# Residual load on its own semaphore in setup; preparation's small loads moved from SyncE's to ScalarE's queue

### What is the reference?

```python
def first_block(x, c, ctx, c_ctx, w_ada, b_ada, g_mix, w_in, ...):
    mod = jax.nn.silu(c) @ w_ada[l] + b_ada[l]
    modc = jax.nn.silu(c_ctx) @ w_ada[l] + b_ada[l]
    sh1, sc1, gt1, sh2, sc2, gt2 = jnp.split(mod[:, None, :], 6, axis=-1)
    csh1, csc1, cgt1, csh2, csc2, cgt2 = jnp.split(modc[None, None, :], 6, axis=-1)
    lam = (jnp.exp(jnp.sum(lam_q1[l] * lam_k1[l]))
           - jnp.exp(jnp.sum(lam_q2[l] * lam_k2[l])) + lam_init)
    h = rmsnorm(x, g_mix[l]) * (1.0 + sc1) + sh1
    hc = rmsnorm(xc, g_mix[l]) * (1.0 + csc1) + csh1
    y, y_c = token_mixers(h, hc, w_in[l], w_out[l], sink[l], ...)
    x = x + gt1 * y
    h2 = rmsnorm(x, g_ffn[l]) * (1.0 + sc2) + sh2
    x = x + gt2 * hier_moe(h2, ...)
    return rmsnorm(x, g_final)
```

### What was edited?

In setup the load of the residual counts on a semaphore of its own, `x_loaded`. TensorE's first wait no longer includes it; ScalarE waits for it at the end of its part of the stage, so the stage still ends after the load has landed. In prepare, the 13 small loads and the two bias broadcasts are issued from ScalarE's queue, ahead of its Gelu activations, and the pieces of `w_ada` are the first thing that SyncE's queue issues. No computation is changed.

```diff
@@ setup
-        loaded, silued, modded, turned, drained = (s.sem(x) for x in ("loaded", "silued", "modded", "turned", "drained"))
+        loaded, x_loaded, silued, modded, turned, drained = (
+            s.sem(x) for x in ("loaded", "x_loaded", "silued", "modded", "turned", "drained"))
...
             act.dma_start(core.ident, t["ident"]).then_inc(loaded, 16)
-            act.dma_start(core.x[:], t["x"][0].rearrange("(b p) d -> p b d", p=P)).then_inc(loaded, 16)
+            act.dma_start(core.x[:], t["x"][0].rearrange("(b p) d -> p b d", p=P)).then_inc(x_loaded, 16)
             act.wait_ge(turned, 1)
             for i in range(2):
                 nc.scalar.activation(core.silu_c[:, :, i], PS[:, 6, KT * i:KT * (i + 1)], ACT.Silu).then_inc(silued, 1)
             for i in range(4):
                 ada.copy_row(act, i, i, i)
+            act.wait_ge(x_loaded, 16)
 
         @s.block.tensor
         def _(pe):
-            pe.wait_ge(loaded, 16 * (len(gains) + 5))
+            pe.wait_ge(loaded, 16 * (len(gains) + 4))
@@ first_mixers, stage "prepare"
                     @s.block.sync
                     def _(sp):
-                        for dst, src in loads:
-                            sp.dma_start(dst, src, allow_slow_non_contiguous=True).then_inc(loaded, 16)
-                        for i, c0 in enumerate((2 * D, 5 * D)):
-                            sp.dma_start(brow[:, i, :], t["b_ada"][0][c0:c0 + D].partition_broadcast(P)).then_inc(biased, 16)
                         ada.feed(sp)
...
                     @s.block.scalar
                     def _(act):
+                        for dst, src in loads:
+                            act.dma_start(dst, src, allow_slow_non_contiguous=True).then_inc(loaded, 16)
+                        for i, c0 in enumerate((2 * D, 5 * D)):
+                            act.dma_start(brow[:, i, :], t["b_ada"][0][c0:c0 + D].partition_broadcast(P)).then_inc(biased, 16)
                         v0v = v0.rearrange("p (b g) d -> p b (g d)", b=TB)
                         nc.scalar.activation(v0v, proj[:, :, OFF["bv"]:OFF["bv"] + 256], ACT.Gelu_apprx_tanh).then_inc(gelued, 1)
```

### What does the profiler show before the change?

How to read it: one execution, slowest core, us unless ns; L and a number is a source line. 1 busy time by engine, 2 the same in 40 slices (tenths; PEclk the granted TensorE clock), 3 DMA queues, 4 the chain that set the end, 5 groups by cost and what they waited for, 6 DMA issues and landing times. The chain is left out here.

```text
span 3184.5 us, 30649 instructions
## 1 busy us (share of the span) xinstructions
PE 2620.1 (82%) x11785; PEld 2115.3 (66%) x11785; DVE 1460.8 (46%) x1892; ACT 1086.5 (34%) x1399; POOL 212.6 (7%) x208
## 2 busy tenths in 40 slices
PE   4779997489992959879678998989875796789988
PEld 1554776468772846667567887777775675678876
DVE  1325564468885253634335552203476343355522
ACT  2211432157773223523324442132333233244421
POOL 0011000100001000000000000041254000000000
PEclk8889857689996965989889999999766898899999
DMA  4226500379993210014013332222100140123322
GB/s 172 68 91 238 177 1 14 134 289 392 392 392 130 87 44 2 1 64 131 33 37 84 93 106 73 76 90 81 68 1 1 57 139 33 45 76 100 99 73 86
DMA packets 249317, 339.86 MB, mean 107 GB/s; under 512 B 14304, under 2 KB 125672, under 8 KB 249192
## 3 DMA queue, kind: packets, MB, share of 16 engines
q1 hardware_dynamic: 242208, 315.27, 29.6%
q10 hardware_dynamic: 4680, 14.49, 1.2%
q0 software_dynamic: 2304, 8.39, 0.7%
HBM read 305.60 MB, written 32.51 MB: 106 GB/s over the span
## 5 line engine op out<-in xcount | busy, mean ns | idle before, releaser
L147 DVE TENSOR_TENSOR weight_slots_rounded<-weight_slots,weight_slots_rounded 128x2048 fp32r<-128x2048 f32 (+1 forms) x131 | 292.8, 2243 | 680.8 <-ACT weight_slots_rounded L137 680.7
L383 PE MATMUL psum<-weight_slots_rounded,features_high_rounded 128*128 128x512 f32 (+1 forms) x1600 | 496.2, 393 | 46.1 <-PEq L192 35.4
L137 ACT CAST weight_slots_rounded<-weight_slots 128x2048 fp32r<-128x2048 f32 (+1 forms) x146 | 272.0, 1871 | 732.3 <-DMA weight_slots<-in_ffn_w_down 184.7
L2143 PE MATMUL psum<-features_high_rounded,weight_slots_rounded 128*128 128x512 f32 x1408 | 438.1, 392 | 1.5 <-PEq L192 1.5
L383 PEld LDWEIGHTS psum<-weight_slots_rounded,features_high_rounded 128*128 128x128 f32 x1600 | 304.7, 192 | 109.8 <-issue 47.9
L383 PE MATMUL psum<-weight_slots_rounded,features_low_rounded 128*128 128x512 f32 (+1 forms) x800 | 313.3, 392 | 0.0
L2143 PEld LDWEIGHTS psum<-features_high_rounded,weight_slots_rounded 128*128 128x128 f32 x1408 | 266.9, 190 | 58.1 <-issue 2.0
L2143 PE MATMUL psum<-features_low_rounded,weight_slots_rounded 128*128 128x512 f32 x704 | 276.2, 392 | 0.0
L1422 DVE TENSOR_TENSOR weight_slots_rounded<-weight_slots,experts_weights_high 128x2048 fp32r<-128x2048 f32 x102 | 232.5, 2291 | 53.5 <-ACT experts_weights_high L1355 52.5
L383 PE MATMUL psum<-weight_slots_rounded,ffn_hidden_high 128*128 128x512 f32 x704 | 223.4, 398 | 19.3 <-PEq L192 19.3
L1355 ACT CAST experts_weights_high<-weight_slots 128x2048 fp32r<-128x2048 f32 x102 | 194.2, 1907 | 83.9 <-PE psum L1293 25.1
(11 more groups left out here) (559 smaller groups left out, 4122.7 us busy)
## 6 DMA issues: line engine op xcount, KB each, us to landing
weight_slots<-in_ffn_w_up SPq DMA_DIRECT2D x88, 512.0 KB, 5.2
weight_slots<-in_w_gate SPq DMA_DIRECT2D x34, 1024.0 KB, 9.7
weight_slots<-in_w_up SPq DMA_DIRECT2D x34, 1024.0 KB, 9.8
weight_slots<-in_w_down SPq DMA_DIRECT2D x34, 1024.0 KB, 8.7
weight_slots<-in_w_ada SPq DMA_DIRECT2D x24, 1024.0 KB, 8.9
weight_slots<-in_ffn_w_down SPq DMA_DIRECT2D x20, 1024.0 KB, 5.0
weight_slots<-in_xa_w_kv SPq DMA_DIRECT2D x16, 1024.0 KB, 5.2
weight_slots<-in_hgrn_w_in SPq DMA_DIRECT2D x16, 1024.0 KB, 5.3
```

Of the source, the lines that this page charges most:

```text
L137: self.nc.scalar.copy(self.hi(n, shape), self.raw(n, shape)).then_inc(self.rounded, 1)
L147: eng.tensor_tensor(self.lo(n, shape), self.raw(n, shape), self.hi(n, shape).bitcast(F32), ALU.subtract).then_inc(self.split, 1)
L383: mm = nc.tensor.matmul(core.PS[:, 4 * half + b, 0:cols], a, wt, start=k == 0 and i == 0, stop=k == last_k and i == 2)
L2143: mm = nc.tensor.matmul(bank(m, g), wt, a[:, k, :], start=k == 0 and x == 0, stop=k == KT - 1 and x == 2)
```

### What were the times without the change?

| | |
|---|---|
| time, median of 3 | 3186.34 us (3182.15 to 3191.32) |
| profiled execution | 3186.26 us, span 3184.5 us |
| mean granted TensorE clock | 0.868 |
| TensorE matmul busy | 2620.1 us (82%) |
| VectorE busy | 1460.8 us (46%) |
| ScalarE busy | 1086.5 us (34%) |
| GpSimd busy | 212.6 us (7%) |
| data moved by DMA | 339.86 MB, mean 107 GB/s |

### What was predicted before the run?

TensorE's waits for transfers before its w_ada products were taken to lie on the path in both stages. Savings of 9.8 us in setup and 11 us in preparation, about 20.8 us, gave 3166 us, range 3159 to 3176 us.

### Did it help?

New time over old: 0.9946, so faster.

The changed kernel takes 3167.3 us (median of 6, 3165.11 to 3172.67). The kernel before, with runs on the same chip added, takes 3182.11 us (median of 6, 3181.28 to 3191.32). The ratio is 0.9946, 95% interval 0.9936 to 0.9956, which is 17.2 us less (14.0 to 20.4 us) of 3182.1 us. The profiled execution of the changed kernel took 3165.11 us, with a span of 3163.3 us.

A forecast was written before the change was run, and what follows sets the result against it.

The forecast's parts named there:

- the residual's load was what setup waited for, and the gain is all of it: Setup: TensorE's first transpose, released by the identity instead of the residual, starts near 10.5 us instead of 20.27, 9.8 us less.
- in preparation the first piece comes 11 us sooner: Preparation: the first w_ada piece lands near 220.5 us, 11 us less, with 15 issues and 1 MB of broadcasts not ahead.
- what pays is that the pieces go first: Preparation, SyncE's queue: the 15 other issues (7.2 us) are out of the way of the w_ada pieces.
- VectorE's chain starts 1 to 4 us later and stays hidden: Preparation: Gelus begin 7 us later, VectorE's chain 1 to 4 us later; TensorE still ends last, near 278 us.
- the products perhaps lose 1 us of slow start: Preparation: TensorE's products (57.8 us) stay limited by TensorE and perhaps lose 1 us of slow start, clock granted at 0.56.
- The way to the other side: Later program: granted clock (0.868 average) 1% lower, adding 26 us on 2620 us of matmul, giving 3192 us; slower 0.02.

### Why was the prediction right, and which of its terms were off?

The prediction was 3166 us (3159 to 3176), with 20.8 us saved; measured were 3167.3 us and, by the ratio, 17.2 us saved (14.0 to 20.4). The sum was 3.6 us too large: by the traces 2.1 us of that were put too high in setup and 0.8 us in preparation, and the rest is within the noise. The time came out within 1.3 us because a second error went the other way: the forecast started from 3186.3 us, the median of the three runs at hand, while with more runs the kernel before measured 3182.1 us. That closeness is luck; the saving of 17.2 us is what the mechanism has to be judged by.

**Main cause.** In both stages TensorE's products with `w_ada` end last, and they started late: in setup behind a transfer that they do not need, the residual, and in preparation behind loads that were issued ahead of their own. The first product now starts 7.7 us earlier in setup and waits 7.15 us instead of 17.39 us in preparation, the products keep their lengths (29.9 us and 57.9 us), and the stage after both starts 17.6 us earlier. With the setup part alone the kernel took 8.6 us less (5.4 to 11.8), with the preparation part alone 8.9 us less (5.4 to 12.7), so the two add within the noise, and nothing downstream takes them back: from the end of preparation to the memory cross-attention of the second block the changed kernel takes 1132.0 us against 1132.2 us before, and from the end of that stretch to the end of the program 1520.6 us against 1520.4 us.

**Step: the residual's load was what setup waited for, and the gain is all of it.** Right in kind, with the size off: 9.8 us were forecast and 7.7 us came. The identity, now the last load waited for, was put at 4 us after its issue and landed 5.9 us after it. With the weight pieces of setup held back until the small loads had landed, the transpose that needs the identity started 1.9 us after the identity's issue. The 4 us between 1.9 and 5.9 us are the price of sharing the DMA engines, which moved 378 GB/s in those 5.9 us; the forecast had allowed for it only "a little". By the Trainium skill, "DMA: Bandwidth & Descriptors", section "Queues, rings and completion order", each DMA engine takes turns between the queues that have work for it, packet by packet. I read from this that a small load on another queue shares the engines with the big ones and is slowed by them, and the 5.9 us against 1.9 us here agree.

**Step: in preparation the first piece comes 11 us sooner.** Right, and 0.8 us too large: the wait fell by 10.24 us. It splits as the forecast said. The pieces are issued 7.18 us sooner after the stage's first issue (222.63 - 215.45 us before; now they are the first), and the first product follows the issue after 6.16 us instead of 9.21 us, 3.05 us less, since the broadcasts' megabyte is no longer ahead. Put back in front of the pieces, with all small loads left on the other queue, the broadcasts cost 0.9 us of issues and 4.3 us of data and made TensorE wait 12.30 us. The stage became 4.15 us longer and not 5.2 us, as the clock happened to come up sooner and shortened the products by 1.0 us.

**Step: what pays is that the pieces go first.** The forecast spoke of issues out of the way and left open whether a second queue was needed. It hardly is: with everything on SyncE's queue, six pieces first, then the small loads, then the rest, 9.0 of the stage's 10.1 us remained, and the kernel took 3168.2 us. The last 1.1 us were lost on the seventh piece, issued behind the small loads, for which TensorE waited 1.5 us. And with the small loads on ScalarE's queue but the pieces held until they had landed, the stage took 76.9 us against 77.0 us before the change, so the other queue gave nothing as long as the pieces came after the loads. This is in line with what the Trainium skill says in "DMA: Bandwidth & Descriptors", section "Issuing engines are not separate DMA queues": transfers of all queues run on the same DMA engines and interleave, and a second issuing engine saves only issue time. The 1.1 us here are of that kind.

**Step: VectorE's chain starts 1 to 4 us later and stays hidden.** The size was wrong, the conclusion held by little. The last small load landed 11.8 us after its issue, and the 15 issues took 13.8 us instead of 7.2 us, so VectorE started 23.49 us after its last copy instead of 10.72 us, 12.8 us later. The last of these loads, in the changed kernel:

```profile
219.34 0.73 ACTq L728 DMA_DIRECT2D prepare_lambdas<-in_lam_k  x1
```

ScalarE's Gelus, which the forecast put 7 us later, began 13.8 us later, behind its own slow issues, and VectorE did not wait for them. VectorE's chain ended at 268.97 us. Three of the four gate additions, which before had each waited some 6 us for TensorE, now ran back to back, and VectorE then waited just 1.18 us for the last product. Another 1.2 us of delay and VectorE would have set the end of the stage. With the pieces held back until the small loads had landed, VectorE started after 10.77 us, so the delay is contention with the pieces and no property of ScalarE's queue.

**Step: the products perhaps lose 1 us of slow start.** Whether meant as a gain or as a cost, it did not come: the products took 57.94 us against 57.81 us. The first five microseconds of products ran at a granted clock of 0.50, the lower of its two levels (1.2 GHz), after an idle stretch of 17 us as after one of 7 us. With the two broadcasts put back ahead of the pieces, after an idle stretch of 12 us, it was 0.66 and the products took 56.93 us, so the 1 us exists, but the length of the wait does not decide it; what does was not measured. Windows of the changed kernel (length, busy time by engine, granted clock, DMA share, GB/s):

```profile
214.10:219.10 5.00, 5.00 (x6) 0.72 (x7) 0.00 (x0) 0.00 (x0) 0.00 (x0) 0.50 0.87 260
219.10:229.10 10.00, 10.00 (x25) 2.00 (x24) 0.00 (x0) 4.57 (x4) 0.00 (x0) 0.99 1.09 362
```

Before, the clock of the first five was 0.50 too:

```profile
231.80:236.80 5.00, 4.96 (x6) 0.73 (x7) 4.71 (x11) 1.70 (x3) 4.45 (x11) 0.50 1.05 388
```

**The way to the other side** was a clock 1% lower later on. It did not come: the mean granted clock was 0.870 in the changed kernel's profiled execution (0.866 to 0.870 over its six) against 0.868. In the second block's memory cross-attention the profiled execution of the kernel before was granted 0.87 and 0.82 in two stretches where the changed kernel had 0.90 and 0.86, and took 3.6 us longer there. Executions with only one part of the change were as short there as the changed kernel, so these 3.6 us belong to that one execution and are not counted in the saving.

### What carries over to other kernels?

When a stage begins with loads of several kinds, find the engine that ends the stage and issue first what its first instruction needs; that order was worth 9.0 us here, the second queue 1.1 us more, each read from one profiled execution. Count on a semaphore only the loads that the waiting instruction reads, as one large load at the end of a shared count cost 7.7 us. Then look at what now comes late: small loads beside a saturated stream of weights landed after 12 us instead of 4 to 5 us, and the engine that needs them had 1.2 us left before it would have set the end.

### What did the runs show of the hardware that I had not expected?

Issuing a DMA became slower while weight pieces were in flight, on either queue. A load of 16 KB took ScalarE's queue 0.45 us to issue with no pieces in flight; in the changed kernel, with the pieces in flight, the slowest such issue took 1.80 us, and ScalarE's own next work, which stands behind the issues, had to wait. The 15 issues took 7.2 us from SyncE's queue ahead of the pieces, 13.8 us from ScalarE's queue beside them, 7.3 us from ScalarE's queue with the pieces held back, and 14.1 us from SyncE's queue behind six pieces. The price is not the same everywhere: in setup, with six pieces in flight, ScalarE's 16 issues took 6.9 us against 6.0 us with the pieces held back. Timeline of ScalarE, first of the changed kernel, then of the one whose pieces waited for the small loads:

```profile
216.82 1.80 ACTq L728 DMA_DIRECT2D prepare_lambdas<-in_lam_k  x1
...
221.81 1.28 ACT L732 ACT_TABLE_LOAD   x1 [14.23 <-issue]
```

```profile
213.95 0.45 ACTq L729 DMA_DIRECT2D prepare_lambdas<-in_lam_q  x1
```

Six pieces issued one behind the other on SyncE's queue took 7.04 us with nothing on the other queue, and 10.23 us beside ScalarE's issues, although the quickest issue of such a piece takes 0.37 us. ScalarE's first own work in the stage came 14.23 us after its last copy; its 15 issues took 13.8 us, 6.6 us more than the same 15 took before on SyncE's queue. What in the queue holds an issue back was not measured.
